# Where in the weight stream an expert's gathered tokens are rounded and split

### What is the reference?

```python
def swiglu(h, w1, w3, w2):
    return (jax.nn.silu(h @ w1) * (h @ w3)) @ w2

def moe_ffn(h, w_router, w1, w3, w2):
    ...
    out = jnp.zeros_like(h)
    for e in range(N_EXPERTS):
        out = out + combine[..., e:e + 1] * swiglu(h, w1[e], w3[e], w2[e])
    return out
```

### What does the change do?

The place at which the tokens are handled moves from ahead of slot 2 (the third) to ahead of slot 1 (the second), on ScalarE and VectorE alike, as both read `HE_AT`. VectorE's wait for the rounded slot comes after its `gather_turned` in place of before it; in all other slots nothing stands between the two places. TensorE's program is untouched.

```diff
-HE_AT, Y_AT, W_AT, SELECT_AT, ROW_AT, SUM_AT = 2, 3, 6, 8, 14, 26
+HE_AT, Y_AT, W_AT, SELECT_AT, ROW_AT, SUM_AT = 1, 3, 6, 8, 14, 26
...
             def expert(e, i, last_of=None):
                 for n in range(S_EXPERT):
-                    dve.wait_ge(S["hi_ready"], i * S_EXPERT + (n + 1))
                     if n == HE_AT:
                         gather_turned(i)
+                    dve.wait_ge(S["hi_ready"], i * S_EXPERT + (n + 1))
                     if n in ACT_AT:
```

### Where does the old version spend its time?

One profiled execution on the slowest core, in us unless ns is written; L12 is line 12 of the kernel. 1 busy time (PEld: TensorE's weight loads), 2 busy tenths in 40 slices (PEclk: granted clock), 3 DMA queues, 4 the chain that ended last, 5 costly groups with the idle time before them and its releaser, 6 DMA issues.

```text
span 1983.8 us, 34332 instructions
## 1 busy us (share of the span) xinstructions
PE 1902.5 (96%) x14001; PEld 1586.9 (80%) x14001; DVE 1339.9 (68%) x1479; ACT 976.8 (49%) x957; POOL 43.9 (2%) x42
## 2 busy tenths in 40 slices
PE   8999998899999999989799999999999999999996
PEld 6877886899988778967688787887878788788875
DVE  7485345444434374453588888888888888888885
ACT  2232321344311213210577767777777777767763
POOL 0000000000000000000000000000000000000000
PEclk9989989999999899989699999999999999999998
DMA  8522005344443431034399999999999999999982
GB/s 336 131 88 86 2 3 229 145 171 170 171 148 107 108 110 44 4 138 163 147 366 361 372 372 363 362 369 368 377 360 367 367 358 375 367 370 359 418 331 87
DMA packets 70398, 474.70 MB, mean 239 GB/s; under 512 B 8721, under 2 KB 10929, under 8 KB 15065
## 3 DMA queue, kind: packets, MB, share of 16 engines
q1 hardware_dynamic: 65312, 451.27, 60.7%
q0 software_dynamic: 4672, 20.74, 3.4%
q10 hardware_dynamic: 304, 1.08, 0.1%
HBM read 463.92 MB, written 11.30 MB: 240 GB/s over the span
## 4 chain that ended last, share of the span: by engine, by line
PE 48%; ACT 2%; DVE 1%; issue 1%; DMA 0%; DVEq 0%; ACTq 0%
PE bank L462 46%; PE bank L1257 1%; ACT w_hi L1304 1%; PE bank L1183 0%; DVE he_lo L2326 0%; DMA arena<-tokens_dram,token_i 0%; PE bank L1193 0%; DVE arena L2320 0%; ACT he_hi L1304 0%; DVE arena L1711 0%; ACT L1304 0%; DVE w_lo L2373 0%; DVE x L2339 0%; ACT arena L1304 0%; DVE rstd L1709 0%
## 5 line engine op out<-in xcount | busy, mean ns | idle before, releaser
L2373 DVE TENSOR_TENSOR w_lo<-ring,w_hi 128x2048 fp32r<-128x2048 f32 x336 | 754.9, 2284 | 42.0 <-ACT w_hi L1304 40.6
L1304 ACT ACTIVATE w_hi<-ring 128x2048 fp32r<-128x2048 f32 x336 | 625.3, 1911 | 30.1 <-DMA ring<-wstream_dram 29.0
L462 PE MATMUL bank<-arena,ring 128*128 128x280 f32 (+2 forms) x1856 | 434.3, 395 | 18.7 <-DVE arena L1938 7.8
L462 PEld LDWEIGHTS bank<-arena,ring 128*128 128x128 f32 (+1 forms) x1856 | 340.5, 192 | 99.1 <-issue 22.2
L1304 ACT ACTIVATE arena<-bank 128x280 f32<-128x280 f32 (+9 forms) x292 | 131.3, 467 | 559.6 <-PE bank L462 525.3
L462 PE MATMUL bank<-w_hi,he_hi 128*128 128x512 f32 x896 | 361.0, 403 | 9.0 <-DVE he_lo L2326 8.5
L462 PE MATMUL bank<-w_lo,he_hi 128*128 128x512 f32 x896 | 353.5, 394 | 0.0
L462 PE MATMUL bank<-w_hi,he_lo 128*128 128x512 f32 x896 | 353.3, 394 | 0.0
L462 PEld LDWEIGHTS bank<-w_hi,he_hi 128*128 128x128 f32 x896 | 168.8, 188 | 49.7 <-issue 11.9
L462 PEld LDWEIGHTS bank<-w_hi,he_lo 128*128 128x128 f32 x896 | 168.8, 188 | 41.0
L462 PEld LDWEIGHTS bank<-w_lo,he_hi 128*128 128x128 f32 x896 | 169.2, 189 | 36.1
(11 more groups left out here) (277 smaller groups left out, 1766.5 us busy)
## 6 DMA issues: line engine op xcount, KB each, us to landing
ring<-wstream_dram SPq DMA_DIRECT2D x427, 1024.0 KB, 6.5
parts_dram<-zeros_dram POOLq DMA_DIRECT2D x1, 2112.0 KB, 14.0
s<-s_dram POOLq DMA_DIRECT2D x2, 1024.0 KB, 13.7
o_rw_dram<-s POOLq DMA_DIRECT2D x2, 1024.0 KB, 12.5
arena<-parts_dram POOLq DMA_DIRECT2D x2, 1024.0 KB, 11.5
x<-x_dram SPq DMA_DIRECT2D x2, 560.0 KB, 4.4
y_dram<-arena SPq DMA_DIRECT2D x4, 264.0 KB, 2.2
arena<-s_b_dram POOLq DMA_DIRECT2D x2, 512.0 KB, 6.5
```

Of the source, the lines that this page charges most:

```text
L462: return nc.tensor.matmul(out, lhsT, rhs, start=start, stop=stop, **k)
L1304: return nc.scalar.activation(out, in_, func, **k)
L2373: v.tensor_tensor(w_lo[n % RING], slot(n), w_hi[n % HALVES].bitcast(F32), ALU.subtract)\
```

### How fast was the old version?

| what | before |
|---|---|
| time, median of 3 runs | 1978.61 us (1977.94 to 1981.24) |
| the profiled execution, its span | 1983.8 us |
| TensorE matmuls busy over the span | 1902.5 us (96%) |
| VectorE, ScalarE busy over the span | 1339.9 us (68%), 976.8 us (49%) |
| experts (about 971 to 1945 us): busy in 1107 to 1207 | TensorE 100.00, VectorE 87.91, ScalarE 69.39 of 100 us |
| granted TensorE clock, DMA busy share there | 1.00, 0.98 (370 GB/s) |
| one slot's remainder on VectorE, rounding on ScalarE | 2284 ns, 1911 ns |
| 36 matmuls (three slots) in a row, from 1084.62 | 8.35 us |

### What was expected?

TensorE was taken as the bound in the expert stretch, busy throughout outside the change of expert. Removing 4.5 us at the later starts and 2.4 us at the first, together 6.9 us, gave 1971.7 us, range 1969 to 1976.

### What happened to the run time?

Change in run time: -0.29%.

| what | before | after |
|---|---|---|
| time, median of 7 runs each, in one session | 1981.24 us | 1975.00 us (1973.63 to 1977.21) |
| ratio to before, 95% interval | | 0.9971 [0.9960, 0.9981] |
| the same in a second session: 21 and 6 runs | 1981.58 us | 1972.11 us, ratio 0.9958 [0.9945, 0.9971] |
| span of the profiled execution | 1983.8 us | 1973.5 us |

The change makes the kernel 0.3 to 0.4% faster, 6 to 9 us by the medians.

A forecast was written before the change was run, and what follows sets the result against it.

The forecast's parts named there:

- The six later starts: At six later experts the tokens' remainder would end before TensorE asks, so the whole wait goes: 4.5 us for six.
- The first expert (expert 0): TensorE would start at 969.05 in place of 971.45, 2.4 us off; the rest of the wait stays.
- the last expert has no wait to lose: At the last expert's start TensorE had no wait for the tokens' remainder, so nothing was counted there.
- The feared other side: Near-limit weight stream; second slot's later remainder holds TensorE about half a microsecond at all eight starts: 1983 us; slower 0.03.

### Why was the prediction right, and what its sum left out?

The prediction gave 1971.7 us from 1978.6, a gain of 6.9 us, by the removal of TensorE's idle time ahead of each expert. Measured were 1975.0 against 1981.24 us, and 1972.11 against 1981.58 in a second session: gains of 6.2 and 9.5 us by the medians, or 5.7 and 8.3 by the ratios 0.9971 and 0.9958.

- **The main cause.** Before, TensorE stood idle for the remainder of the gathered tokens (`he_lo`) 8.5 us in seven times; after, 1.5 us in one. Everything else in the expert stretch already kept TensorE busy without a break, so each microsecond of that idle time came off the end. From the turning of the first gathered tokens to the last expert's first matmul the profiles give 866.26 us before and 857.97 after (857.85 in a second profile). The Trainium skill, in "Perfetto Trace Analysis", section "Optimization Strategy", says to look for the gaps on the engine that one optimizes, find what they wait for, and make that start sooner; the trace agrees, with 8.5 us of such gaps found and 7.0 of them closed, by a start that came sooner.
- **The six later starts: 4.5 us predicted.** They went entirely, and the move to the second slot does it: with that move alone (VectorE still waiting for the slot's rounding first) the waits fell to the 4.0 us of expert 0, and the kernel took 1974.64 us, ratio 0.9969 [0.9959, 0.9980]. With the tokens left at the third slot and only VectorE's order changed, 0.48 us stayed at each start, since VectorE came free from the second slot just then.
- **The first expert (expert 0): 2.4 us predicted, 2.5 measured** (3.99 to 1.49 us). That part is the work of the order, by which VectorE takes the tokens' remainder before it waits for the next rounded slot: with the order alone the wait was also 1.5 us, with the slot alone 4.0. There the tokens come late, VectorE has nothing else to do, and what it waited for was one rounding of a weight slot (1.9 us) that the remainder doesn't use. So both halves of the change are wanted, for different starts: the slot alone gave 5.3 us over the stretch, the order alone 3.8 and the two together 8.3. That is less than their sum, since the order alone also takes a little (0.76 to 0.48 us) from each later wait: the waits fell by 4.5, 4.1 and 7.0 us.
- **What the sum left out inside the stretch, 1.3 us.** The stretch shrank by 8.3 us, the waits by 7.0. The listed wait is counted from the end of the last matmul. But in a run each matmul takes 0.39 to 0.40 us and the next one starts 0.23 us after it, and across a wait this overlap is lost too. In the kernel before, the matmuls on either side of the start of expert 1 and of the last expert:

```profile
1095.33 0.40 PE L462 MATMUL bank<-w_hi,at_lo 128*128 128x512 f32 x1
1096.48 0.49 PE L462 MATMUL bank<-w_hi,he_hi 128*128 128x512 f32 x1 [0.76 <-DVE he_lo L2326]
...
1831.33 0.40 PE L462 MATMUL bank<-w_hi,at_lo 128*128 128x512 f32 x1
1831.75 0.47 PE L462 MATMUL bank<-w_hi,he_hi 128*128 128x512 f32 x1
```

At expert 1 they start 1.15 us apart in place of 0.23: 0.92 us lost, 0.16 more than the 0.76 of the bracket, so by estimate 1.0 us over the six starts. At the last expert they start 0.42 us apart, so 0.2 us was lost there as well, though no wait is listed; after the change it is 0.23. The prediction's step that the last expert has no wait to lose was off by that much. At expert 0 the granted clock, 0.50 behind the wait in both kernels, came back sooner in the changed kernel: from 4 to 6 us after the start it was 0.77 before and 0.99 after, and the first 72 matmuls took 18.89 in place of 19.28 us, 0.4 us. The length of the wait alone doesn't set this, as behind a wait of 2.7 us, with the tokens at the fourth slot, they took 19.73. These terms make 1.6 us, 0.3 more than was measured; that rest was not traced.
- **What lies behind the stretch, 1.5 us the other way.** From the last expert's first matmul to the end the profile takes 152.1 us before and 153.5 after. In the last expert 12 matmuls took 4.54 us at a granted clock of 0.63, where they take 2.98 at 1.00 before. Whether the change has a part in this is not shown: in the profiles of the two halves of the change the same piece took 153.4 and 154.3 us with those 12 matmuls at 2.98, and the kernel before is the shortest of all. What was left out in front and this nearly cancel: the profiles' totals from the turning on, 1018.3 and 1011.5 us, differ by 6.8 where 6.9 was forecast. That the size came out so well is in part luck.
- **The feared other side.** A weight stream near its limit, with TensorE only meeting later weights, didn't come: TensorE waited 0.5 us in one time for a slot's remainder both before and after. The DMA engines' busy share of 0.96 to 0.98 was no sign of a bound here; ScalarE's waits for the stream even fell from 29.0 to 3.0 us. When the tokens were moved to the fourth slot, the added idle time was not made up: the kernel took 2003.27 us, 21.7 more.

### What carries over to other kernels?

Where an engine is busy all but a few short gaps, add up the gaps and look, at each, for what the releasing engine did just before: an in-order engine that waits for, or works on, something that the gap's owner needs only a step later. Such gaps can have two causes that take two cures. At the later experts the tokens stood one weight slot too late in VectorE's and ScalarE's queues; at the first one VectorE waited for a slot's rounding before work that didn't need it. So test each cure alone, and read it by the waits in the trace over a stretch anchored at an event, as the times alone could not tell a gain of 3.8 us from none. Lengthening a gap is not the mirror image of closing it: 12.5 us more idle time on TensorE cost 21.7 us, as the granted clock fell behind most of the longer waits.

### What did the runs show of the hardware that was not expected?

- With the tokens at the fourth slot, TensorE waited 2.2 to 2.7 us at each of seven later starts, with steady work of over 120 us between them, and at six of the seven the granted clock fell to its lower level right behind the wait (mean 0.56 to 0.65 over the first 4 us; matmuls 0.43 us apart in place of 0.23; the levels are 1.2 and 2.4 GHz), at about 1.6 us each. Behind the waits of 0.76 us of the kernel before it fell at none of six starts. At one start the same 2.68 us left the clock at 1.00, so the length of the wait alone doesn't decide it. The Trainium skill, in "TensorE: Matmul & The Clock Gate", section "What's actually happening", says that the clock gate follows how busy the array has lately been and knows only those two levels. On the levels the trace agrees: the spacing of 0.43 us is close to twice 0.23.
- In the last expert TensorE had a wait of 1.22 us in all the profiles read. The 12 matmuls behind it ran partly at the lower clock, in 4.54 us, in both profiles of the changed kernel; in the kernel before, with the slot alone, with the order alone and with the tokens at the fourth slot they took 2.97 to 2.98 us. Timeline of TensorE after:

```profile
1909.66 1.11 PE L1193 MATMUL bank<-ident,arena 128*128 128x128 f32 x6 [1.22 <-DVE x L2339]
1910.70 0.51 PE L462 MATMUL bank<-w_hi,at_hi 128*128 128x512 f32 x1
...
1911.84 0.63 PE L462 MATMUL bank<-w_lo,at_hi 128*128 128x512 f32 x1
```

Why the clock fell there and not in the other kernels was not tried, and stays open.

- ScalarE's waits for weight slots were 29.0 us before and 23.2 with the order alone, where TensorE's short waits stood at six later starts, and 3.0 to 7.2 us in the others, the one at the fourth slot included; the median time from issue to landing of a 1 MB slot was 6.5 and 6.1 us there, and 4.8 to 4.9 in the others. TensorE's waits for weight remainders were 0.5 to 1.1 us in all of them. Nothing here explains the difference, and at this depth of prefetch it cost nothing that these runs show.
